# Gate activations, state-block turns, filler matmuls and state updates reordered in the mixer of a hybrid decoder step

### What is the reference?

```
n = RMSNorm(h);  u = n @ W_in            # columns: z | xBC | dt | q | k | v
SSD:  conv on xBC, SiLU, chunked scan (chunks of 128; samples carry their old state),
      D skip, y = y * SiLU(z), grouped RMSNorm
attn: dilated sliding-window attention with ALiBi, RMSNorm
h = h + concat(SSD, attn) @ W_out
h = h + MoE(RMSNorm(h))                  # top-4 of 32 experts, clamped SwiGLU
y = RMSNorm_final(h)
```

### What does the change do?

- ScalarE no longer applies SiLU to z in pieces in the step `gates`, between the attention steps. It does so later, one token tile at a time (`gate_silu`), around the gathering of the old rows and the copy of the first chunk's state; users of z wait for their own tile. Two one-element activations that loaded the tables for Exp and Sqrt are gone.
- VectorE turns the first four state blocks one at a time between the last attention steps instead of together, and waits for six loaded states. It also makes all four lane groups of the sample queries (`old_queries`), of which ScalarE made two.
- On TensorE the query replication (`crep`) comes ahead of `gram`, the second decay batch ahead of the first `old_round`, and two 128x512 matmuls with an unused result (`stay_busy`) are put in.
- The step `dt_rest` on VectorE is merged into `dt_sum`. On GpSimd the first decay batch comes ahead of the last transposition of z.
- On VectorE `weights(7)` comes after the samples' carried rows, and `new_states(0)` ahead of the scaling of tile 1.
- In `mixed(0, 1)` the four state rounds move from matmuls 2, 5, 7 and 10 to 3, 6, 9 and 11, and the last state's transposes from 6 to 5, between the first and the second round.

```diff
--- before.py
+++ after.py
@@ -206,7 +206,7 @@
     steps.extend([("ptrans", 6), ("ptrans", 7), ("dt", 0), ("sums", 1)])
     steps.extend(("pv", t) for t in range(3, 5))
     steps.append(("dt_sum", 0))
-    steps.extend([("pv_new", 0), ("p_score", 0), ("dt_rest", 0)])
+    steps.extend([("pv_new", 0), ("p_score", 0)])
     proj(28)
     steps.extend([("gather_o", 0), ("p_trans", 0)])
     steps.extend([("p_trans", 1), ("p_score", 1)])
@@ -216,12 +216,12 @@
     proj(30)
     steps.extend([("p_out", 2), ("p_trans", 4), ("p_out", 3), ("p_trans", 5), ("p_score", 3)])
     proj(31)
-    steps.extend(("blocks", b) for b in range(4))
-    steps.extend([("p_out", 4), ("p_trans", 6), ("p_out", 5)])
+    steps.extend([("p_out", 4), ("p_trans", 6), ("p_out", 5), ("blocks", 0)])
     steps.extend(("pv", t) for t in range(8, 10))
-    steps.extend([("p_trans", 7), ("gates", 0), ("pv_new", 1)])
-    steps.extend([("p_out", 6), ("p_out", 7), ("gather_o", 1)])
-    steps.extend([("gram", 0), ("crep", 0)])
+    steps.extend([("p_trans", 7), ("pv_new", 1), ("blocks", 1)])
+    steps.extend([("p_out", 6), ("p_out", 7), ("gather_o", 1), ("blocks", 2)])
+    steps.append(("crep", 0))
+    steps.extend([("gram", 0), ("blocks", 3)])
     return steps
 
 
@@ -243,6 +243,7 @@
 TILE_ORDER = (0, 2, 1)
 CHUNK_ORDER = (2, 0, 1)
 CHUNK_TURN = {c: i + 1 for i, c in enumerate(CHUNK_ORDER)}
+GATE_TURN = {0: 1, 2: 2, 1: 3}
 BATCHES = [(2, 0)] + [(c, hb) for c in range(2) for hb in range(4)]
 ROUNDS = [(g, half) for half in range(2) for g in range(G)]
 ITEM_AT = {item: n for n, item in enumerate(ITEMS)}
@@ -586,7 +587,7 @@
                         if b == 6:
                             sp.wait_ge(sem("go_ps"), 2)
                         sp.dma_start(state[:, b].rearrange("p g j n -> p g (j n)"),
-                                     a["state_ssm"][0, SAMPLE_OF[b]].rearrange("h p n -> (h p) n").rearrange("(g p j) n -> p g (j n)", g=G, j=4)).then_inc(sem("states_in" if b < 4 else "states_late"), 16)
+                                     a["state_ssm"][0, SAMPLE_OF[b]].rearrange("h p n -> (h p) n").rearrange("(g p j) n -> p g (j n)", g=G, j=4)).then_inc(sem("states_in" if b < 6 else "states_late"), 16)
                 if n >= MIX_RING:
                     mix_used(sp, n - MIX_RING)
                 if item[0] == "w_in":
@@ -648,7 +649,7 @@
                     sp.wait_ge(sem("y_sums"), 9)
                     sp.wait_ge(sem("fin_out"), 16)
                 elif n == 1:
-                    sp.wait_ge(sem("states_late"), 16 * 8)
+                    sp.wait_ge(sem("states_late"), 16 * 6)
                 elif n == 4:
                     sp.wait_ge(sem("mixT_ps"), len(MIX_TURNS))
                 elif 4 < n < UNITS:
@@ -769,9 +770,9 @@
                                         ALU.mult).then_inc(sem("Xd_ready"), 1)
 
             pool.wait_ge(sem("w_used"), NT // 2)
+            decays_in(0)
             nc.gpsimd.tensor_copy(d3(dAx[0:NS], 16), dA[0:NS, 32:48].unsqueeze(2).broadcast_to([NS, H, 16])).then_inc(sem("dAx_ready"), 1)
             blocks_to_rows(30)
-            decays_in(0)
             pool.wait_ge(sem("silu_ready"), CT)
             pool.wait_ge(sem("pv_ps"), 2)
             pool.wait_ge(sem("ps_biased"), 2)
@@ -811,7 +812,7 @@
                                                d3(ex[2][0:NS, 0:16], 8).unsqueeze(3).broadcast_to([NS, G, 8, 16]), ALU.mult)
             last.then_inc(sem("Xs_ready"), 1)
             pool.wait_ge(sem("Xs_ready"), 1)
-            pool.wait_ge(sem("z_ready"), 1)
+            pool.wait_ge(sem("z_ready"), GATE_TURN[2])
             pool.wait_ge(sem("yd_out"), 2)
             pool.wait_ge(sem("mix_ready"), 2)
             pool.wait_ge(sem("leA_ready"), 9)
@@ -838,7 +839,7 @@
             pool.wait_ge(sem("conv_out"), 16 * (DB + 1))
             pool.wait_ge(sem("fin_out"), 16)
             pool.wait_ge(sem("ssm_s_out"), 16 * 4)
-            pool.wait_ge(sem("states_late"), 16 * 8)
+            pool.wait_ge(sem("states_late"), 16 * 6)
 
         @block.scalar
         def _(act):
@@ -935,6 +936,12 @@
 
                 act.wait_ge(sem("old_ps"), 2)
                 nc.scalar.activation(d3(old_rows, P), ps[:, 2:4, 0:P], ACT.Copy).then_inc(sem("old_rows_ready"), 1)
+
+            def gate_silu(c):
+
+                n = ROWS[c]
+                wait_natural(act, "z")
+                nc.scalar.activation(z[0:n, c], z[0:n, c], ACT.Silu).then_inc(sem("z_ready"), 1)
 
             for kind, i in STEPS:
                 if kind == "proj" and i in OUT_ON_ACT:
@@ -982,24 +989,7 @@
                 elif kind == "p_trans":
                     act.wait_ge(sem("ppT_ps"), i + 1)
                     nc.scalar.activation(PTp[:, i % 2, :], ps[:, 6, 0:3 * P], ACT.Copy).then_inc(sem("ppT_act"), 1)
-                elif kind == "gates":
-                    gate_tiles = [n for n in TURNED if TILES[n][0] == "z"]
-                    act.wait_ge(sem("natural"), TURNED.index(gate_tiles[-1]))
-                    nc.scalar.activation(z[:, 0, 0:6 * P], z[:, 0, 0:6 * P], ACT.Silu)
-                    nc.scalar.activation(z[:, 1, 0:6 * P], z[:, 1, 0:6 * P], ACT.Silu)
-                    wait_natural(act, "z")
-                    nc.scalar.activation(z[:, 0:2, 6 * P:SSD], z[:, 0:2, 6 * P:SSD], ACT.Silu)
-                    nc.scalar.activation(z[0:NS, 2], z[0:NS, 2], ACT.Silu).then_inc(sem("z_ready"), 1)
-                    nc.scalar.activation(stat[:, 61:62], stat[:, 60:61], ACT.Exp)
-                elif kind == "crep":
-                    act.wait_ge(sem("rep_ps"), 3)
-                    act.wait_ge(zeroed, 5)
-                    for lanes in range(2, 4):
-                        rows = slice(32 * lanes, 32 * lanes + 32)
-                        for r in range(2):
-                            last = nc.scalar.activation(Cq[rows, :, 4 * r:4 * r + 4, 16 * r + lanes:16 * r + 16:4],
-                                                        ps[rows, 3, 0:256].rearrange("p (k b r t) -> p r k b t", k=8, b=4, r=2)[:, r], ACT.Copy)
-                    last.then_inc(sem("Qz_ready"), 1)
+                elif kind == "blocks" and i == 3:
                     chunk_decays(2)
                     chunk_decays(0)
                     act.wait_ge(sem("gram_ps"), 2)
@@ -1018,11 +1008,13 @@
             row_sums(att[0:NS, 2, :], 8)
             chunk_decays(1)
             decay_weights(5)
+            gate_silu(0)
             gather_old_rows()
+            gate_silu(2)
             chunk_sums(0, 1)
-            nc.scalar.activation(stat[:, 61:62], stat[:, 60:61], ACT.Sqrt)
             act.wait_ge(sem("st_ps"), 1)
             nc.scalar.activation(d3(St, 512), ps[:, 2:4, :], ACT.Copy).then_inc(sem("St_ready"), 1)
+            gate_silu(1)
             act.wait_ge(sem("y_sums"), 5)
             nc.scalar.activation(dts[:, 0:9], stat[:, 0:9], ACT.Sqrt, bias=stat[:, 60:61]).then_inc(sem("mix_rt"), 1)
             act.wait_ge(sem("mix_rstd"), 1)
@@ -1272,17 +1264,18 @@
             def turn_blocks(b):
 
                 if b < 4:
-                    dve.wait_ge(sem("states_in"), 16 * 4)
+                    dve.wait_ge(sem("states_in"), 16 * 6)
                 else:
                     dve.wait_ge(sem("old_ps"), 1)
-                    dve.wait_ge(sem("states_late"), 16 * 4)
+                if b >= 6:
+                    dve.wait_ge(sem("states_late"), 16 * 2)
                 nc.vector.transpose(turned[b % 4], state[:, b].rearrange("p g j (m c) -> p (g j) m c", m=4)).then_inc(sem("blocks_turned"), 1)
 
             def old_queries():
 
                 dve.wait_ge(sem("rep_ps"), 3)
                 dve.wait_ge(zeroed, 5)
-                for i in range(2):
+                for i in range(4):
                     rows = slice(32 * i, 32 * i + 32)
                     for r in range(2):
                         last = nc.vector.tensor_copy(Cq[rows, :, 4 * r:4 * r + 4, 16 * r + i:16 * r + 16:4],
@@ -1412,10 +1405,8 @@
                     nc.vector.tensor_tensor(u1, u1, raw, ALU.max).then_inc(sem("dt_dve"), 1)
                     dve.wait_ge(sem("dt_act"), 2)
                     nc.vector.tensor_scalar(u1, e1, 1.0, None, ALU.add).then_inc(sem("dt_dve"), 1)
-                elif kind == "dt_rest":
-                    raw, dt, dA = dts[:, 240:288], dts[:, 0:48], dts[:, 48:96]
-                    u1, e1, ln1 = dts[:, 96:144], dts[:, 144:192], dts[:, 192:240]
                     dve.wait_ge(sem("dt_dve"), 3)
+
                     link(nc.vector.tensor_scalar(dt, u1, -1.0, None, ALU.add))
                     link(nc.vector.tensor_scalar(dA, dt, 0.0, None, ALU.is_equal))
                     link(nc.vector.tensor_tensor(dt, dt, dA, ALU.add))
@@ -1532,7 +1523,7 @@
 
             def gated(c, turn):
 
-                dve.wait_ge(sem("z_ready"), 1)
+                dve.wait_ge(sem("z_ready"), GATE_TURN[c])
                 dve.wait_ge(sem("yd_out"), turn)
```

(17 more changed lines are left out.)

### What does the profiler show before the change?

The page is one execution under the profiler, slowest core; times in us unless marked ns, Lnnn a source line. Parts: engine busy times, 40 slices in busy tenths (PEclk is TensorE's granted clock), DMA queues, the critical chain, the costliest instruction groups (busy, mean ns, idle before and its releaser), DMA issues.

```text
span 1215.3 us, 14858 instructions
## 1 busy us (share of the span) xinstructions
PE 1148.2 (94%) x5773; PEld 498.2 (41%) x5788; DVE 372.6 (31%) x761; ACT 239.0 (20%) x451; POOL 137.9 (11%) x317
## 2 busy tenths in 40 slices
PE   9999999999999999999989898989898989899997
PEld 6777665445333333333333232323232323233332
DVE  2568447756303212130303121221212121212122
ACT  2013345355211111201111111111111102020113
POOL 0366767330000000000000000000000000000000
PEclk9999999999999999999999999999999999999999
DMA  9587766579999999999999999999999999999996
GB/s 297 191 275 268 248 230 230 182 279 392 429 428 428 427 429 428 427 430 427 429 429 428 428 429 428 429 429 427 430 428 428 429 429 428 429 429 427 428 428 249
DMA packets 64370, 463.58 MB, mean 381 GB/s; under 512 B 7704, under 2 KB 25268, under 8 KB 38380
## 3 DMA queue, kind: packets, MB, share of 16 engines
q1 hardware_dynamic: 62206, 459.02, 91.8%
q10 hardware_dynamic: 1582, 2.22, 0.5%
q0 software_dynamic: 544, 1.84, 0.4%
HBM read 455.82 MB, written 7.24 MB: 381 GB/s over the span
## 4 chain that ended last, share of the span: by engine, by line
PE 56%; DMA 38%; DVE 3%; issue 1%; ACT 1%; SPq 0%; DVEq 0%; ACTq 0%
DMA ring<-in_w 35%; PE ps L2399 22%; PE ps L1900 10%; PE ps L2423 6%; DMA own<-in_w 3%; PE ps L2317 2%; PE ps L2325 2%; PE ps L2286 2%; PE ps L2319 1%; PE ps L2157 1%; PE ps L1928 1%; DVE ring L1512 1%; PE ps L2335 1%; PE ps L2385 1%; PE ps L1962 1%
## 5 line engine op out<-in xcount | busy, mean ns | idle before, releaser
L2399 PE MATMUL ps<-ring,own 128*64 128x512 f32 x1456 | 326.5, 595 | 31.5 <-DMA ring<-in_w 31.5
L2399 PEld LDWEIGHTS ps<-ring,own 128*64 128x64 f32 x1456 | 103.9, 137 | 236.3 <-issue 178.5
L1771 DVE TENSOR_SCALAR own<-ps 128x512 f32<-128x512 f32 x32 | 22.1, 692 | 556.6 <-PE ps L2399 556.6
L2399 PE MATMUL ps<-own 128*64 128x512 f32 x592 | 134.1, 594 | 11.5 <-DMA own<-in_w 11.5
L2423 PE MATMUL ps<-ring,own 128*64 128x512 f32 x592 | 133.5, 595 | 5.4 <-issue 5.2
L1900 PE MATMUL ps<-own,ring 128*128 128x288 f32 x512 | 130.7, 413 | 0.0
L1900 PEld LDWEIGHTS ps<-own,ring 128*128 128x128 f32 x512 | 96.7, 192 | 30.9 <-issue 5.4
L2423 PE MATMUL ps<-own 128*64 128x512 f32 x432 | 98.4, 595 | 3.9 <-issue 2.6
L2399 PEld LDWEIGHTS ps<-own 128*64 128x64 f32 x592 | 43.0, 137 | 94.8 <-issue 84.6
L2423 PEld LDWEIGHTS ps<-ring,own 128*64 128x64 f32 x592 | 44.0, 137 | 82.9 <-issue 72.5
L1143 ACT ACTIVATE own<-ps 64x512 f32<-64x512 f32 x60 | 35.5, 592 | 205.5 <-PE ps L2423 204.8
(11 more groups left out here) (380 smaller groups left out, 1019.7 us busy)
## 6 DMA issues: line engine op xcount, KB each, us to landing
ring<-in_w SPq DMA_DIRECT2D x128, 2048.0 KB, 38.6
own<-in_w SPq DMA_DIRECT2D x63, 2048.0 KB, 37.4
ring<-in_w_in SPq DMA_DIRECT2D x16, 1024.0 KB, 7.9
ring<-in_cache_win_k SPq DMA_DIRECT2D x8, 1024.0 KB, 5.2
ring<-in_cache_win_v SPq DMA_DIRECT2D x8, 1024.0 KB, 5.1
ring<-in_w_out SPq DMA_DIRECT2D x6, 1024.0 KB, 12.0
ring<-in_state_ssm SPq DMA_DIRECT2D x8, 512.0 KB, 7.1
out_ssm_sample<-ring SPq DMA_DIRECT2D x8, 512.0 KB, 11.3
```

The costliest lines, as they stand in the source:

```text
L1771: nc.vector.tensor_scalar(xg_o, hid[:, 0], LIMIT, None, ALU.min).then_inc(sem("glu_ready"), 1)
L2399: last = nc.tensor.matmul(ps[C * half:C * half + C, 1 + m, :], xT[:, k, C * u:C * u + C], rows[:, D * half + 512 * m:D * half + 512 * m + ...
```

### What were the times without the change?

| | us |
|---|---|
| median of 3 runs | 1217.03 (1216.21 to 1217.17) |
| the profiled execution, its own time | 1217.17 |
| its span | 1215.3 |

### What was expected?

The prediction took the kernel as bound by a chain hopping between engines at the mixer's end, then by DMA of experts' weights; +0.8, +1.2, +0.5 and +1.5 us summed to +4.0, so 1221.0 us, range 1216.5 to 1224.5.

### Did it help?

The kernel now needs 0.64% more time.

The changed kernel took 1225.39 us (median; 1224.54 to 1231.05) against 1217.1 us for the kernel before beside it. The ratio is 1.0064, with a 95% interval of 1.0049 to 1.0079: slower by 0.64%. The profiled execution took 1221.27 us with a span of 1219.5 us and a mean granted clock of 0.999, the lowest time it has; most of its other executions stood at 0.995 or 0.996. The profiled execution of before had 0.997.

The account below looks back on a forecast made before the run.

Parts of the forecast that it names:

- the state rounds: Mixer's tail: first state update one matmul later, eight transposes joining three matmuls in the next gap; together +1.5 us.
- the stretch near 190 us: Attention's end: VectorE takes ScalarE's query copies and turns state blocks, the round of 64 matmuls starts later; net +0.8 us.
- the tail's order: Mixer's tail: one weights batch behind sample work, +0.5 us, and later state update with moved transposes, +1.5 us.
- a later mixer moves the end almost one for one: Experts' weights: loads wait for TensorE to free slots, so a later mixer end moves the kernel's end almost equally.
- The gates ahead of the square root: ScalarE near 214 us: two 1.04 us activations and a 1.28 us table load delay the square root; +1.2 us.
- The further table load: ScalarE at the moved gates: switching the table to the gate function adds another load, within the gates' +1.2 us.
- One batch of weights behind the samples' rows: Mixer's tail: one batch of weights goes behind some 3 us of sample work; +0.5 us.
- regained clock: Round of 64 matmuls at 194 to 196 us: a kept clock gives back up to 1.34 us of its 3.29 us.
- The rival: Filler matmuls keep the clock, decays start 1 us sooner, later delays hide behind TensorE's queue: 1214.7 us; faster given 0.14.

### Why was the prediction right in direction and wrong in size?

The prediction said slower, 1221.0 us, at most 1224.5; the kernel took 1225.39 us, 8.3 us more than before where 4.0 were forecast. The main cause of the measured outcome is a longer chain of waits through the mixer, about 7.0 us at equal clock, in four places that add up. With three of the four undone together (the last ten small VectorE operations on dt, called the dt chain; the gates; and the order of the weights batch and the state rounds, called the tail) the kernel took 1218.14 us, where the changed kernel beside it took 1222.92 and the kernel before 1215.67: 4.8 us for these three, 2.5 us for the rearranged stretch near 190 us, 7.3 in all. What is left of the first 8.3 us, about 1 us, may go with the granted clock; that is argued from the mean clocks, not shown.

Start-to-start times of TensorE's matmuls in the traces carry the sum. The columns are the kernel before, the changed kernel, and the changed kernel with one part put back: the dt chain in a step of its own; the gates between the attention steps; the order of one weights batch and the state rounds; and all three together.

| stretch, us | before | changed | dt back | gates back | tail order back | all three back |
|---|---|---|---|---|---|---|
| projection to projection near 155 us | 7.58 | 8.50 | 7.57 | 8.49 | 8.51 | 7.58 |
| last attention gather to second old round (64 matmuls each) | 20.36* | 20.93 | 20.93 | 23.20* | 23.61* | 20.98 |
| second old round to the samples' output projection | 48.35 | 52.22 | 52.22 | 51.04 | 49.87 | 48.68 |

The starred ones have a stretch at 0.50 in them, the others a clock of 1.00. The kernel before lost 1.65 us to it in the second row: the 64 matmuls of the first old round took 3.29 us instead of 1.95, and the pair behind them 1.41 instead of 1.10. Without that it would be 18.7 us, so at equal clock the change adds 0.9 + 2.2 + 3.9 = 7.0 us. The fastest executions at a mean clock of 0.999 agree: 1221.27 us for the changed kernel, and 1214.19 and 1214.05 us for the kernel before in its two later timings, 7.1 and 7.2 us less. The first two traces are only 3.8 us apart at the samples' projection because the one of the kernel before had lost those 1.65 us and 1.6 us more ahead of 152 us, with a clock of 0.83 at 10 to 20 us.

Set against the forecast: the dt chain measured 0.9 us where nothing was forecast; the stretch near 190 us 2.5 us where 0.8 was; the gates 1.2 where 1.2 was; the tail's order 2.35 where 2.0 was.

Point by point:

- **That a later mixer moves the end almost one for one: right.** The samples' projection starts 3.79 us later (259.90 against 256.11 us), and the span is 4.2 us longer. In all nine traces, of seven kernels, the span ends 959.2 to 960.0 us behind that start, wherever it lies between 255.46 and 267.91 us. The weights' loads fall to 185 GB/s at 300 to 310 us, from 347.
- **The gates ahead of the square root, forecast +1.2 us: right.** With them back, the stretch was 1.18 us shorter. The square root had slipped by 1.89 us against the second old round (8.36 us behind it, from 6.47), so some 0.7 us of it did not reach the projection, as forecast. The further table load, for the gates' function, starts at 207.17 us and moved nothing: TensorE's wait for ScalarE behind it is 0.50 us in both kernels. The load in front of the square root took 1.28 us. The Trainium skill (ScalarE: Activation LUTs, What ACT_TABLE_LOAD costs) states about 1283 ns for the load, which agrees, and some 1.38 us of drain on top, which this trace doesn't show: the square root starts 1.30 us behind the start of its load, and the load 1.06 us behind the start of a gate that takes 1.05 us.
- **One batch of weights behind the samples' rows, and the state rounds, forecast 0.5 + 1.5 = +2.0 us: right, a little low.** With both orders back the stretch was 2.35 us shorter. The two were put back together, but the trace divides them: 0.82 us ahead of the first state round, where the weights batch was moved (0.5 forecast), 0.85 us for the round that starts one matmul later, and 0.67 us in the gap behind it, where the second round came 4.72 us behind the first instead of 4.06. For the last two the forecast had a third of 2.84 us and 0.7 us, which add up to 1.65 and not to the 1.5 that it used.
- **The stretch near 190 us, where VectorE takes over query copies and block transpositions, forecast net +0.8 us: this step failed.** Alone it cost 2.5 us: 2.2 us up to the second old round at equal clock, and 0.3 us that remain behind it (48.68 against 48.35 us). The forecast set up to 1.34 us of regained clock against the work moved onto VectorE. The work itself came out near the upper end of what this implies (0.8 + 1.34 = 2.1 us); the gain is what failed. It was read from one execution of the kernel before at a mean clock of 0.997, while most of that kernel's executions stand at 0.998 and have less to regain. And it isn't dependable: in three traces with these unused matmuls the clock was at 0.50 here for 6.8 us, where the kernel before had 3.4 us. In the longest of these the stretch took 23.6 us against 20.9 at full clock, 2.7 us, where the kernel before loses 1.65.
- **Where that work stands on the path.** The samples' decay batch starts 6.79 us behind the last attention gather instead of 3.64, since a transposition of 1.22 us and eight copies in 2.56 us now run on VectorE ahead of the operations that it waits for. Before, four copies in 1.24 us ran behind them. No run separates the copies, the transpositions and the new order, so this is read from the trace and not shown part by part. The unused matmul between the two decay batches costs little at full clock by estimate: the second batch started at 195.45 us, and the exponential on ScalarE that it waits for ended at 195.18.
- **What the lower clock costs.** The Trainium skill (TensorE: Matmul & The Clock Gate, Terms) puts the penalty of a throttled time at that time times (1 - K/N), half of it at the lower level. For the kernel before this fits: a mean clock of 0.91 over 2 us and 0.75 over 6 us is an estimated 3.4 us at 0.50, half of it 1.7, and 1.65 were measured. For the 6.8 us at 0.50 in the trace of the changed kernel with the tail's order back it would give 3.4 where 2.7 were measured. TensorE has a pause of 0.94 us there at full clock and none in that trace, so part of the slower work filled a pause.
- **The dt chain was left out of the sum.** Merged into the step ahead of the first prompt scores, ten small operations on VectorE (150.98 to 153.96 us) run before the scores' maxima; TensorE waited 0.56 and 0.97 us for the exponentials and transposes behind them, where it had waited 0 and 0.67. With these operations put back the stretch was 0.93 us shorter. The forecast put this at nothing without a reason. The rows that would have told it were there: before, the same ten operations ran from 155.14 us on, behind the first scores' maxima, while ScalarE computed the exponentials.
- **The rival, that the unused matmuls keep the clock and the time falls: wrong in the time, open in part for the clock.** Without them the kernel took 1224.84 us against 1222.92, with overlapping intervals, and in its trace the clock was low for 10.2 us instead of 6.8. So they seem to shorten the slow stretch, but in three of seven traces that have them the clock fell all the same, and part of what they cover is pauses that the reordering itself made.

What stays open: which part of the rearranged stretch makes its 2.5 us, what makes the clock fall in one execution and not in another in the first 20 us or near 160 and 221 us, and the difference between the 8.3 us of the first timing and the 7.3 us of the second was not split further.

### What carries over to other kernels?

When steps are merged or moved in a common order, ask of each engine separately what now stands ahead of the operation that another engine waits for; ten operations of 0.2 to 0.5 us each ahead of a maximum cost 0.93 us. Work that looks like relief on one engine (four copies, a few transpositions) must be priced on the receiving engine from one hand-over to the next, here from the attention's gather to the samples' decay batch: 3.6 us that became 6.8. A gain from a clock that one trace happened to lose should not be booked in full against such a cost. And when two traces differ in granted clock, compare them stretch by stretch at equal clock before summing: their spans showed 4.2 us of a 7 us chain.

### What did the runs show of the hardware?

The same program had its TensorE clock at 0.50 in different places in different executions: nowhere in one trace, at 12 to 18, 162 to 165, 196 to 203 and 227 to 230 us in another, and near 221 us in a third, with times of 1221.27, 1229.23 and 1222.66 us. Without the two unused matmuls it was at 0.50 from 192 to about 202 us, and the second decay batch (two matmuls of 128x512) took 2.04 us there instead of 1.02; the 64 small matmuls of an old round took 3.3 to 3.6 us instead of 1.95. VectorE's and ScalarE's times did not change with it (a transposition 1.24 us, an exponential 0.60 us in both).
